# The last layer norm of a decoder trunk: its second token tile split over ScalarE, Pool and VectorE

## The diff under test

Tile 1 is scattered and added first. ScalarE then sums it (a Copy with an accumulator), sums the squares of its centred values (Square with bias and accumulator), takes the root with the scale and epsilon folded in, and, once VectorE has given the reciprocal, writes `(x - mean) * rstd` into a free area, the upper half first. Pool multiplies the upper half by the gain and adds the shift; VectorE does the same to the lower half, after it has done tile 0 in the old way. The store of tile 1 waits for both.

```diff
+        late = sb("late", [P, 4])
+        sb("pad", [P, 12])
...
+        squares, x_gain = a_w, x_slot
...
             for t in range(TT):
-                sp.wait_ge(x_new, 3 * 2 * TT + 2 * t + 2)
+                sp.wait_ge(x_new, 3 * 2 * TT + 2 + t)
+                if t == 1:
+                    sp.wait_ge(t1_out, 1)
                 sp.dma_start(out[0, t * P:t * P + P, :], xn[:, t, :]).then_inc(done, 16)
...
+            pool.memset(late[:, 3:4], EPS).then_inc(eps_set, 1)
+
+            pool.wait_ge(par_in, 16 * 9)
+            pool.wait_ge(t1_act, 5)
+            pool.tensor_tensor(xn[:, 1, 512:1024], x_gain[:, 512:1024], gb[:, 0, 512:1024], ALU.mult).then_inc(t1_gain, 1)
+            pool.wait_ge(t1_gain, 1)
+            pool.tensor_tensor(xn[:, 1, 512:1024], xn[:, 1, 512:1024], gb[:, 1, 512:1024], ALU.add).then_inc(t1_out, 1)
...
+            act.wait_ge(t1_sum, 2)
+            act.activation(squares, xn[:, 1, :], ACT.Copy, accum_out=late[:, 0:1]).then_inc(t1_act, 1)
+            act.wait_ge(t1_act, 1)
+            act.activation(late[:, 1:2], late[:, 0:1], ACT.Copy, scale=-1.0 / D).then_inc(t1_act, 1)
+            act.wait_ge(t1_act, 2)
+            act.activation(squares, xn[:, 1, :], ACT.Square, bias=late[:, 1:2], accum_out=late[:, 2:3]).then_inc(t1_act, 1)
+            act.wait_ge(t1_act, 3)
+            act.wait_ge(eps_set, 1)
+            act.activation(rstd[:, 1, 1:2], late[:, 2:3], ACT.Sqrt, bias=late[:, 3:4], scale=1.0 / D).then_inc(t1_sd, 1)
             norm_root(3, 0)
-            norm_root(3, 1)
+            act.wait_ge(t1_rstd, 1)
+            act.activation(mv[:, 1, 0:1], late[:, 1:2], ACT.Identity, scale=rstd[:, 1, 2:3]).then_inc(t1_act, 1)
+            act.wait_ge(t1_act, 4)
+            for half in range(2):
+                cols = slice(512 * (1 - half), 512 * (1 - half) + 512)
+                act.activation(x_gain[:, cols], xn[:, 1, cols], ACT.Identity, bias=mv[:, 1, 0:1], scale=rstd[:, 1, 2:3]).then_inc(t1_act, 1)
...
-                dve.wait_ge(sc_ps, 2 * t + half + 1)
+                dve.wait_ge(sc_ps, 2 * (1 - t) + half + 1)
...
-            layer_norm(3, last_add)
+            dve.wait_ge(y_added, TT)
+            for half in range(2):
+                last_add(1, half).then_inc(t1_sum, 1)
+            for half in range(2):
+                mine(last_add(0, half))
+                settle()
+                mine(dve.bn_stats(stat[:, 0, half, :], xn[:, 0, 512 * half:512 * half + 512]))
+            settle()
+            mine(dve.bn_aggr(mv[:, 0, :], stat[:, 0, :, :].rearrange("p a b -> p (a b)")))
+            settle()
+            dve.tensor_scalar(rstd[:, 0, 0:1], mv[:, 0, 1:2], EPS, None, ALU.add).then_inc(ln_var, 1)
+            dve.wait_ge(par_in, 16 * 9)
+            mine(dve.scalar_tensor_tensor(out=xn[:, 0, :], in0=xn[:, 0, :], scalar=mv[:, 0, 0:1], in1=gb[:, 0, :],
+                                          op0=ALU.subtract, op1=ALU.mult))
+            dve.wait_ge(t1_sd, 1)
+            dve.reciprocal(rstd[:, 1, 2:3], rstd[:, 1, 1:2]).then_inc(t1_rstd, 1)
+            dve.wait_ge(ln_sd, 3 * TT + 1)
+            mine(dve.reciprocal(rstd[:, 0, 2:3], rstd[:, 0, 1:2]))
+            settle()
+
+            for half in range(2):
+                cols = slice(512 * half, 512 * half + 512)
+                dve.scalar_tensor_tensor(out=xn[:, 0, cols], in0=xn[:, 0, cols], scalar=rstd[:, 0, 2:3], in1=gb[:, 1, cols],
+                                         op0=ALU.mult, op1=ALU.add).then_inc(x_new, 1)
+            dve.wait_ge(t1_act, 6)
+            mine(dve.tensor_tensor(xn[:, 1, 0:512], x_gain[:, 0:512], gb[:, 0, 0:512], ALU.mult))
+            settle()
+            dve.tensor_tensor(xn[:, 1, 0:512], xn[:, 1, 0:512], gb[:, 1, 0:512], ALU.add).then_inc(x_new, 1)
...
-            for t in range(TT):
+            for t in (1, 0):
                 for half in range(2):
-                    if t == 0:
+                    if t == 1:
                         pe.wait_ge(yl, half + 1)
```

More of the change, by code:

```diff
@@ L173, in trunk @@
         runs = sb("runs", [1, 2], mybir.dt.int32)
-        sb("pad", [P, 16])
+        late = sb("late", [P, 4])
+        sb("pad", [P, 12])
         with nc.sbuf_tensor("arena", [P, 17200], F32) as arena:
@@ L324, in trunk @@
         y_back = [sem(f"y_back{t}") for t in range(TT)]
+        t1_sum = sem("t1_sum")
+        t1_act = sem("t1_act")
+        t1_sd = sem("t1_sd")
+        t1_rstd = sem("t1_rstd")
+        t1_gain = sem("t1_gain")
+        t1_out = sem("t1_out")
+        eps_set = sem("eps_set")
         done = sem("done")
@@ L1383, in _ @@
                 dve.tensor_tensor(y_lo[:, cols], ps[:, 4 + half, :], y_hi[:, cols].bitcast(F32), ALU.subtract).then_inc(yl, 1)
+            own_sem[0] = ln_seq
+            own.n, own.loops = 0, []
             def last_add(t, half):
                 cols = slice(512 * half, 512 * half + 512)
-                dve.wait_ge(sc_ps, 2 * t + half + 1)
+                dve.wait_ge(sc_ps, 2 * (1 - t) + half + 1)
                 return dve.scalar_tensor_tensor(out=xn[:, t, cols], in0=ps[:, 2 * t + half, :], scalar=rank[:, 3, t:t + 1], in1=xn[:, t, cols],
                                                 op0=ALU.mult, op1=ALU.add)
-            layer_norm(3, last_add)
+            dve.wait_ge(y_added, TT)
[25 more added lines that the diff above has]
+            dve.tensor_tensor(xn[:, 1, 0:512], xn[:, 1, 0:512], gb[:, 1, 0:512], ALU.add).then_inc(x_new, 1)
         @block.tensor
```

## The computation

```python
def layer_norm(x, g, b):
    xf = x.astype(jnp.float32)
    mu = jnp.mean(xf, axis=-1, keepdims=True)
    var = jnp.mean(jnp.square(xf - mu), axis=-1, keepdims=True)
    return ((xf - mu) * lax.rsqrt(var + LN_EPS) * g.astype(jnp.float32) + b.astype(jnp.float32)).astype(x.dtype)
...
def reference(x, ...):
    for l in range(DEPTH):
        ...
        x = layer_norm(DEEPNORM_ALPHA * x + h, ln_mix_g[l], ln_mix_b[l])
        if l % 2 == 0:
            f = swiglu(x, ffn_w_in[e], ffn_w_down[e])
        else:
            f = moe_swiglu(x, moe_router[e], moe_w_in[e], moe_w_down[e])
        x = layer_norm(DEEPNORM_ALPHA * x + f, ln_ffn_g[l], ln_ffn_b[l])
    return x
```

## Baseline

| what | value |
|---|---|
| time, median of 3 runs | 1536.0 us (1535.93 to 1536.82) |
| profiled execution, its own time | 1539.5 us |
| profiled execution, span | 1537.7 us |
| busy share of PE, DVE, ACT, POOL | 96%, 76%, 63%, 2% |
| last TensorE matmul of the experts ends | about 1520.5 us |
| first add of the last norm starts | 1522.70 us |
| last VectorE instruction of the norm ends | 1534.63 us |
| granted TensorE clock, mean | 0.984 |

### Profiler output for the unedited kernel

One profiled execution on the slowest core, in us unless ns is written; L12 is line 12 of the kernel. 1 busy time (PEld: TensorE's weight loads), 2 busy tenths in 40 slices (PEclk: granted clock), 3 DMA queues, 4 the chain that ended last, 5 costly groups with the idle time before them and its releaser, 6 DMA issues.

```text
span 1537.7 us, 20755 instructions
## 1 busy us (share of the span) xinstructions
PE 1477.0 (96%) x7803; PEld 1270.1 (83%) x7803; DVE 1173.6 (76%) x903; ACT 972.5 (63%) x791; POOL 36.2 (2%) x39
## 2 busy tenths in 40 slices
PE   6999989999899879999999999999999999999996
PEld 6898779999788768888888888888888888888884
DVE  3589665445644579897898898898888978978997
ACT  4565534434355438777777777778678678767762
POOL 2000100000000010000000000000000000000020
PEclk9999999999999889999999999999999999999998
DMA  9543289545453239999999999999999999999992
GB/s 326 184 140 122 89 305 357 193 164 185 168 168 136 83 110 370 403 372 380 400 377 362 407 370 366 407 374 365 402 379 359 404 383 365 394 393 361 384 401 99
DMA packets 152888, 461.60 MB, mean 300 GB/s; under 512 B 7407, under 2 KB 29999, under 8 KB 152848
## 3 DMA queue, kind: packets, MB, share of 16 engines
q1 hardware_dynamic: 147056, 439.72, 76.3%
q0 software_dynamic: 5792, 21.34, 4.0%
HBM read 444.71 MB, written 16.32 MB: 300 GB/s over the span
## 4 chain that ended last, share of the span: by engine, by line
PE 90%; DVE 6%; ACT 2%; issue 1%; DMA 1%; SPq 0%; DVEq 0%; ACTq 0%
PE ps L1407 87%; PE ps L1852 2%; DVE w_lo L863 1%; DMA raw<-in_even_w_in_dram 1%; DVE stat L940 1%; ACT w_hi L574 1%; DVE xn L948 1%; DVE xn L955 0%; PE ps L1832 0%; DVE t_lo L869 0%; DVE xn L968 0%; PE ps L1497 0%; ACT arena L609 0%; PE ps L1433 0%; ACT arena L630 0%
## 5 line engine op out<-in xcount | busy, mean ns | idle before, releaser
L863 DVE TENSOR_TENSOR w_lo<-raw,w_hi 128x2048 fp32r<-128x2048 f32 x240 | 540.4, 2285 | 82.6 <-ACT w_hi L574 82.5
L574 ACT ACTIVATE w_hi<-raw 128x2048 fp32r<-128x2048 f32 x240 | 451.7, 1915 | 126.3 <-PE ps L1407 116.7
L863 DVE TENSOR_TENSOR spare<-raw,spare 128x2048 fp32r<-128x2048 f32 x168 | 377.8, 2286 | 72.0 <-ACT spare L574 72.0
L1407 PE MATMUL ps<-spare,t_hi 128*128 128x512 f32 x1344 | 415.3, 390 | 0.0
L1407 PE MATMUL ps<-w_hi,t_hi 128*128 128x512 f32 x872 | 345.4, 396 | 7.9 <-DVE t_lo L869 3.5
L574 ACT ACTIVATE spare<-raw 128x2048 fp32r<-128x2048 f32 x168 | 318.1, 1917 | 40.4 <-PE ps L1407 25.5
L1407 PE MATMUL ps<-w_hi,t_lo 128*128 128x512 f32 x872 | 341.9, 392 | 0.0
L1407 PE MATMUL ps<-w_lo,t_hi 128*128 128x512 f32 x872 | 341.4, 392 | 0.0
L1407 PEld LDWEIGHTS ps<-spare,t_hi 128*128 128x128 f32 x1344 | 251.1, 188 | 51.3
L1407 PE MATMUL ps<-spare,t_lo 128*128 128x512 f32 x672 | 261.6, 389 | 0.0
L1407 PE MATMUL ps<-t_hi,w_hi 128*128 128x256 f32 x672 | 194.5, 289 | 6.2 <-DVE w_lo L1078 3.1
(11 more groups left out here) (221 smaller groups left out, 868.6 us busy)
## 6 DMA issues: line engine op xcount, KB each, us to landing
raw<-in_moe_w_in_dram SPq DMA_DIRECT2D x224, 1024.0 KB, 7.6
raw<-in_moe_w_down_dram SPq DMA_DIRECT2D x112, 1024.0 KB, 8.3
raw<-in_ffn_w_in_dram SPq DMA_DIRECT2D x22, 1024.0 KB, 5.3
raw<-in_even_w_in_dram SPq DMA_DIRECT2D x17, 1024.0 KB, 11.1
raw<-in_odd_w_qkv_dram SPq DMA_DIRECT2D x12, 1024.0 KB, 5.0
raw<-in_ffn_w_down_dram SPq DMA_DIRECT2D x11, 1024.0 KB, 5.0
rows_by_slot<-arena POOLq DMA_DIRECT2D x1, 8704.0 KB, 34.0
raw<-in_even_w_out_dram SPq DMA_DIRECT2D x6, 1024.0 KB, 4.9
```

What stands on the lines that cost most here:

```text
L574: act.activation(cut_hi[cut_slot(n)], raw[:, n % RAW, :], ACT.Copy).then_inc(hi_done, 1)
L863: dve.tensor_tensor(cut_lo[slot], raw[:, n % RAW, :], cut_hi[slot].bitcast(F32), ALU.subtract).then_inc(lo_done, 1)
L1407: return pe.matmul(o, a, b, start=start, stop=True, skip_group_check=True)
```

## Measured

Run time went up by 0.88%.

The kernel after takes 1548.8 us (median of 4 runs, 1548.18 to 1553.25) against 1536.26 us before (median of 4 runs): a ratio of 1.0088, 95% interval 1.0073 to 1.0104. It is 12.5 us slower by the medians and about 13.5 us by the ratio, where the forecast was 2.8 us faster. Its profiled execution has a span of 1546.3 us at a mean granted TensorE clock of 0.985, against 1537.7 us and 0.984.

The account below looks back on a forecast made before the run. TensorE was taken to bound the kernel up to the last expert and VectorE's chain the tail; of at most 3.05 us less VectorE work, 2.8 us was expected off 1536.0, giving 1533.2 us, range 1532.4 to 1534.7.

Parts of the forecast that it names:

- up to the last expert TensorE sets the pace, and the change leaves all of that alone: Everything before the tail: TensorE bounds it and the change has no effect there; only the tail, set by VectorE, changes.
- slow passes on Pool: Tail, tile 1: Pool's passes taking about 3.5 us each beside VectorE's would give 1538 us; slower by over 0.2%: chance 0.03.
- VectorE's share of the tail: Tail, tile 1: VectorE's work falls from about 6.0 us by 3.05 us, the most the change can bring.
- The order and the early steps: Tail up to tile 0's end: ScalarE's sums for tile 1 run beside VectorE's work on tile 0.
- ScalarE's root: Tail, tile 1: ScalarE's sums and small steps end near 1527.2, before VectorE's reciprocal near 1528.5.
- the table load of 1.28 us: Tail, ScalarE's chain for tile 1: even a table load of 1.3 us inside it would just fit.
- The few tenths that stores closer together might cost: End of the tail: tile 0's store starts 1.6 us before tile 1's, against 5.9 before, perhaps costing a few tenths.
- two half-width passes of VectorE at 0.65 to 0.69 us beside Pool: Tail, lower half of tile 1: VectorE's two remaining passes take 0.65 to 0.69 us each, ending at 1531.5.
- Pool's own passes: Tail, upper half of tile 1: estimated from a memset at 1.0 to 1.2 us each, ending between 1531.5 and 1531.9.
- two halves with scale and bias from memory: Tail, tile 1, after the reciprocal: ScalarE needs 0.2 and 0.63 us, so Pool starts near 1529.5.
- The rival named in the prediction: Tail, tile 1: Pool's passes at about 3.5 us each, handover at 1536.5, time 1538 us; slower by over 0.2%: chance 0.03.

## Looking back

### Why the prediction was wrong

**The cause of the outcome.** The changed kernel took 1548.8 us against 1536.26, because the change moved the tensor `spare`, which holds split expert weights, by 32 bytes, off a multiple of 128, and each of the 2016 matmuls that stream it took 6 ns more busy time (389 to 395 ns). The stage of these matmuls became 15.0 us longer (937.8 to 952.8 us, 7.4 ns for each), at a granted clock of 1.00 from 700 to 1200 us in both kernels. Two runs show it: the kernel before with nothing but this 32-byte step took 1550.3 us (ratio 1.0079), and the whole change with the step taken back took 1534.85 us (ratio 0.9984).

**The step that failed: "up to the last expert TensorE sets the pace, and the change leaves all of that alone".** The first half was right, and is why 6 ns on a matmul counted in full. The second half was read from the instructions, which indeed don't change there; the diff's two lines on small tensors were passed over because 4 and 12 columns add up to the old 16. Each tensor is rounded up to 32 bytes, so they take 32 and 64 bytes against 64 before. The prediction gave slower by over 0.2% a chance of 0.03, and had only slow passes on Pool in mind for it.

Of such starts the Trainium skill (page "SBUF — State Buffer", section "Operand start alignment") says that a float32 operand must start at a multiple of 4 bytes, a rule about what is legal and not about speed. The runs agree as far as they go: operands 32 and 64 bytes past a multiple of 128 were used, at a price. For a streamed float32 operand of 512 columns the median matmul was 389 ns at a multiple of 128 bytes, 392 ns at 64 past one, and 394 to 397 ns at 32 past one.

**VectorE's share of the tail.** The forecast was 3.05 us less work for VectorE and 2.8 us less time. In the trace of the whole change with the addresses put back the tail, from ScalarE's first copy after the last expert product to the end of the span, is 16.2 us (1517.33 to 1533.5) against 17.2, so 1.0 us less; the timed saving, 0.16% or 2.5 us, has an interval of 0.04 to 0.27% that holds both figures. That the medians of this kernel and the kernel before lie 2.8 us apart (1534.85 and 1537.69) is therefore no proof of the forecast; as far as the traces tell, it is luck. The order and the early steps were right. In the trace of the changed kernel VectorE ended tile 0 at 7.45 us after its first add (1538.52 plus 1.41, from 1532.48), against 7.4 by the forecast; ScalarE's root came just in time at 1538.19, and the table load of 1.28 us inside ScalarE's chain cost nothing. The few tenths that stores closer together might cost did not show: from VectorE's last pass to the end of the span it was 3.1 us before and with the addresses put back.

**The term that was mis-sized: two half-width passes of VectorE at 0.65 to 0.69 us beside Pool.** From its first add to its last pass VectorE took 10.8 us with the addresses put back and 11.9 before, so about 1.15 us less and not 3.05. The two passes took 1.30 and 1.63 us, 1.6 us more than forecast together. With the addresses put back and Pool left out, VectorE did twice the columns in 1.23 us each. Pool's own passes took 1.34 and 1.58 us against the estimate of 1.0 to 1.2. The rest of the shortfall, up to 0.4 us, is a wait for ScalarE, whose two halves with scale and bias from memory took about 0.8 us each and not 0.63. The rival named in the prediction, Pool's passes at 3.5 us each beside VectorE's, did not happen: they took less than half of that. That the two engines hold each other up was real, but it showed in VectorE's passes, and it is not the cause of the slower time.

On this the Trainium skill (page "SBUF — State Buffer", section "Who interferes with whom") says that a VectorE instruction with two SBUF inputs contends with a GpSimd instruction that reads SBUF, and that the one which comes second waits until the first is done. For VectorE the trace of the change with the addresses put back agrees: Pool's passes ended at 1528.18 and 1529.84 us, VectorE's at 1528.72 and 1530.39, each 0.54 to 0.55 us behind. Pool's second pass began 0.46 us before VectorE's first had ended and took 0.24 us longer than Pool's first (1.58 against 1.34); how much of that is such a wait is not shown.

### What to carry to other kernels

When a change adds or resizes even a 16-byte tensor, compare the start address of every large tensor behind it before and after; a pad that adds up in columns need not add up once each tensor is rounded. Then compare the mean duration of matmul groups that the change doesn't touch: a few ns on thousands of them outweigh microseconds won in a tail. And before half of a pass with two SBUF inputs is given to Pool, reckon that it and VectorE will take turns: here VectorE alone was 0.5 us faster in the trace than the two together (2.5 against 3.0 us from ScalarE's last write to VectorE's end), though the times, at ratios of 0.9985 and 0.9984 to the kernel before, are alike.

### What the runs showed of the hardware that was not expected

- The start of a matmul's moving operand sets its pace in steps: for 512 float32 columns 389 ns at a multiple of 128 bytes, 392 at 64 past, 394 to 397 at 32 past. The kernel before grew by 0.49% with `spare` at 64 past and by 0.79% at 32 past. Why the steps are of this size is open; 96 past and other widths were not tried.
- The stationary operand showed no such cost: with `w_hi` at 32 past, the matmuls that load it and stream 256 columns of `t_hi` kept 288 ns, against 289. The distance between the two operands is off a multiple of 128 there too, which speaks against that distance as the cause, though only at 256 columns. Nor did the users of `arena`: with `arena` alone at 32 past the kernel took 1535.63 us, ratio 0.9989.
- The kernel before varied by more than the first three runs told: 1533.72 to 1539.9 us over 20 runs. The expert stage hardly varied between traces of kernels with `spare` at a multiple of 128 (937.8 us in the kernel before and with `arena` alone moved, 938.2 in the change with addresses put back), while the time to its first matmul went from 574 to 580 us over the traces of all kernels here. So much of the spread probably lies ahead of the stage; the kernel before was traced only once, so this is not shown.
